# Early expert loads, output weights by rows, and four fine first pieces in a one-core decoder layer

## What was changed

Piece 2 is issued between chunks 14 and 15, piece 3 between 16 and 17, piece 4 between 18 and 19. Pieces 2 and 3 trade slots, and the split x (high and low) shares one slot. The two chunks of `w_out` are rows 0 to 511 and rows 512 to 1023 with all columns; all four output tiles take the first chunk, then all four the second. Fine pieces at the start are four. Square sums and products of the second norm are shared out anew between ScalarE and VectorE.

```diff
-FIRST_SLOT_OF = [(10, 6, 5, 8, 7, 2, 0, 3, 1, 4, 9)[n % DEPTH] for n in range(EP * PAIR_CHUNKS)]
+FIRST_SLOT_OF = [(10, 6, 8, 5, 7, 2, 0, 3, 1, 4, 9)[n % DEPTH] for n in range(EP * PAIR_CHUNKS)]
-FINE_TO = 2
+FINE_TO = 4
+        xnH = place("xnH", LOW_X * SLOT + SLOT // 2, [P, DC, T])
-        xnH = place("xnH", ROWS[1] * ROW, [P, DC, T])
         def wait_mix_chunk_used(eng, n):
-            b, before_ = use(U_O + 2 + n - CH_O if n >= CH_O else U_X + 2 * n + 1)
+            if n == CH_O:
+                eng.wait_ge(out_half, 1)
+                return
+            b, before_ = use(U_O + 3 if n > CH_O else U_X + 2 * n + 1)
             eng.wait_ge(full[b], before_ + 1)
         def wait_mix_half_used(eng, n, h):
-            if CH_V <= n < CH_V + 2:
+            if CH_V <= n < CH_V + 2 or n >= CH_O - 2:
                 wait_mix_chunk_used(eng, n)
...
-            for first, w in ((CH_AP, w_attn_proj), (CH_RP, w_rec_proj), (CH_O, w_out)):
-                for j in range(2):
-                    mix_chunk(first + j, w[0][:, j * NB:(j + 1) * NB])
-
+            mix_chunk(CH_AP, w_attn_proj[0][:, 0:NB])
+            sp_.wait_ge(attn_ready, PAIRS)
+            next_expert_load(3)
+            load_biases(sp_, slice(0, 2))
+            mix_chunk(CH_AP + 1, w_attn_proj[0][:, NB:D])
+            mix_chunk(CH_RP, w_rec_proj[0][:, 0:NB])
             wait_mix_chunk_used(sp_, CH_AP - 1)
             next_expert_load(4)
-            wait_mix_chunk_used(sp_, CH_AP + 1)
-            load_biases(sp_, slice(0, 2))
-            next_expert_load(5)
+            mix_chunk(CH_RP + 1, w_rec_proj[0][:, NB:D])
+            for j in range(2):
+                n = CH_O + j
+                wait_mix_chunk_used(sp_, n - RAW)
+                sp_.dma_start(chunk(n).rearrange("p k n -> p (k n)").rearrange("p (k n) -> p k n", k=4),
+                              w_out[0][j * NB:(j + 1) * NB, :].rearrange("(k p) n -> p k n", p=P)) \
+                   .then_inc(slot_full[n % RAW], 16)
+                if j == 0:
+                    wait_mix_chunk_used(sp_, CH_AP + 1)
+                    next_expert_load(5)
             wait_mix_chunk_used(sp_, CH_RP + 1)
             next_expert_load(6)
             wait_mix_chunk_used(sp_, CH_O)
...
-            for n in range(4):
-                t, half = n // 2, n % 2
-                b, before_ = use(U_O + n)
-                for h in range(2):
-                    split(2 * (CH_O + half) + h)
-                pe.wait_ge(free[b], before_)
-                last = token_rows(bank[b], (mergedH, mergedL), t, CH_O + half, merged_ready,
-                                  transposed_meanwhile if n == 3 else None)
-                last.then_inc(full[b], 1)
+            for part in range(2):
+                for n in range(4):
+                    t, half = n // 2, n % 2
+                    b, before_ = use(U_O + n)
+                    if part == 0:
+                        pe.wait_ge(free[b], before_)
+                    elif n == 3:
+                        transposed2(0, 0)
+                        transposed2(0, 1)
+                    for j in range(4):
+                        k = 4 * part + j
+                        if n == 0 and j % 2 == 0:
+                            pe.wait_ge(merged_ready, k // 2 + 1)
+                            split(2 * (CH_O + part) + j // 2)
+                        if part == 1 and n == 3 and j == 3:
+                            transposed2(1, 0)
+                        w = [c.rearrange("p k n -> p (k n)")[:, j * D + half * NB:j * D + (half + 1) * NB]
+                             for c in (w_high(CH_O + part), w_low(CH_O + part))]
+                        last = mm3(bank[b][:, :], (mergedH[:, k, t * P:(t + 1) * P], mergedL[:, k, t * P:(t + 1) * P]),
+                                   w, start=(k == 0), stop=(k == DC - 1))
+                    if part == 1:
+                        last.then_inc(full[b], 1)
+                if part == 0:
+                    last.then_inc(out_half, 1)
...
@@ vector engine, after the output stage
             mean_square(0)
+            dve.wait_ge(rw_in, 16)
+            v.tensor_tensor(rw, rw, pvT[:, PV_N2:PV_N2 + DC].unsqueeze(2).to_broadcast([P, DC, E]), ALU.mult) \
+             .then_inc(rw_ready, 1)
             inv_rms(1, 0)
+            x1(1, 0)
             dve.wait_ge(norms_in, 16)
             for h in range(2):
                 xn2_out(0, h)
-            x1(1, 0)
-            x1_square(1, 0)
-            xn2_product(0)
...
             x1(1, 1)
+            xn2_product(0)
+            dve.wait_ge(square_by_scalar, 2)
+            mean_square(1)
             xn2_product(1)
-            dve.wait_ge(square_by_scalar, 1)
-            mean_square(1)
             choose(0)
```

More of the change, by code:

```diff
@@ L251, in build @@
         logits_full, pos_full = sem("logits_full"), sem("pos_full")
+        out_half = sem("out_half")
         hidden_full, y_full = sem("hidden_full"), sem("y_full")
@@ L342, in half_cols, with half_chunk @@
             return slice(u % 2 * 2 * P, (u % 2 + 1) * 2 * P)
+        def half_chunk(chunk_, u, parts=slice(0, 2)):
+            if u // 2 < CH_O:
+                k = slice(parts.start * DC // 2, parts.stop * DC // 2)
+                return chunk_[:, k, half_cols(u)]
+            k = slice(u % 2 * 2 + parts.start, u % 2 * 2 + parts.stop)
+            return chunk_.rearrange("p k n -> p (k n)").rearrange("p (k n) -> p k n", k=4)[:, k, :]
         HALF_CHUNKS = 2 * MIX_CHUNKS
@@ L1091, in split_high @@
                     return
-                n, c = u // 2, half_cols(u)
+                n = u // 2
                 if u == 0:
@@ L1099, in split_high @@
                 for part in parts:
-                    k = slice(part * DC // 2, (part + 1) * DC // 2)
-                    fn(w_high(n)[:, k, c], chunk(n)[:, k, c], ACT.Copy).then_inc(high, 1)
+                    k = slice(part, part + 1)
+                    fn(half_chunk(w_high(n), u, k), half_chunk(chunk(n), u, k), ACT.Copy).then_inc(high, 1)
             act.wait_ge(pvT_ready, 1)
@@ L1257, in xn2T_out, with square_of_second @@
                    ACT.Copy).then_inc(free[b], 1)
+            def square_of_second(h):
+                b, before_ = use(U_O + 2 + h)
+                act.wait_ge(free[b], before_ + 1)
+                fn(bank[5][:, :], xs[:, 1, h * NB:(h + 1) * NB], ACT.Square,
+                   accum_out=sumsq[:, 1, h:h + 1]).then_inc(square_by_scalar, 1)
             root(1, 0)
@@ L1261, in _ @@
             xn2T_out(0, 1)
+            square_of_second(0)
             xn2T_out(1, 0)
-            b, before_ = use(U_O + 3)
-            act.wait_ge(free[b], before_ + 1)
-            fn(bank[5][:, :], xs[:, 1, NB:D], ACT.Square, accum_out=sumsq[:, 1, 1:2]).then_inc(square_by_scalar, 1)
+            act.wait_ge(square_by_scalar, 1)
+            square_of_second(1)
             root(1, 1)
@@ L1391, in low @@
                 dve.wait_ge(high, 2 * u + 2)
-                n, c = u // 2, half_cols(u)
-                v.tensor_tensor(w_low(n)[:, :, c], chunk(n)[:, :, c], w_high(n)[:, :, c], ALU.subtract) \
+                n = u // 2
+                v.tensor_tensor(half_chunk(w_low(n), u), half_chunk(chunk(n), u), half_chunk(w_high(n), u), ALU.subtract) \
                  .then_inc(low_ready, 1)
@@ L1624, in _ @@
                 xn2_out(0, h)
-            x1(1, 0)
-            x1_square(1, 0)
-            xn2_product(0)
-            dve.wait_ge(rw_in, 16)
-            v.tensor_tensor(rw, rw, pvT[:, PV_N2:PV_N2 + DC].unsqueeze(2).to_broadcast([P, DC, E]), ALU.mult) \
-             .then_inc(rw_ready, 1)
             dve.wait_ge(rb_in, 16)
             x1(1, 1)
+            xn2_product(0)
+            dve.wait_ge(square_by_scalar, 2)
+            mean_square(1)
             xn2_product(1)
-            dve.wait_ge(square_by_scalar, 1)
-            mean_square(1)
             choose(0)
```

## What the kernel has to compute

```python
xn = rmsnorm(x, norm1_scale)
proj = xn @ w_in                      # 1024 -> 7184: q, k, v, forget logits, x_rec, y_rec, gate logits
attn = forgetting_attention(q, k, v, log_sigmoid(f_logit + f_bias))
rec = rg_lru(causal_dwconv(x_rec)) * gelu(y_rec)
merged = g_attn * (attn @ w_attn_proj) + g_rec * (rec @ w_rec_proj)
x = x + merged @ w_out
xn = rmsnorm(x, norm2_scale)
# top 4 of 32 experts by softmax of xn @ router_w + router_b
# each expert: clamped_swiglu(xn @ w1[e] + b1[e]) @ w2[e] + b2[e];  w1 1024x2048, w2 1024x1024
x = x + sum over the 4 chosen experts of gate * expert(xn)
return rmsnorm(x, final_norm_scale)
```

## Baseline

| what | before |
|---|---|
| device time, median of 3 runs | 1214.08 us (1213.46 to 1214.23) |
| profiled execution: its time / its span | 1214.08 us / 1212.3 us |
| TensorE busy | 1125.0 us (93%) |
| VectorE / ScalarE / GpSimd busy | 395.1 / 269.9 / 73.8 us |
| read from HBM | 447.87 MB, 370 GB/s over the span |
| DMA share, GB/s, 190 to 200 us | 0.10, 33 |
| DMA share, GB/s, 210 to 220 us | 0.60, 211 |
| DMA share, GB/s, 230 to 240 us | 0.56, 201 |

### One profiled run, no edit

One profiled execution on the slowest core, in us unless ns is written; L12 is line 12 of the kernel. 1 busy time (PEld: TensorE's weight loads), 2 busy tenths in 40 slices (PEclk: granted clock), 3 DMA queues, 4 the chain that ended last, 5 costly groups with the idle time before them and its releaser, 6 DMA issues.

```text
span 1212.3 us, 14542 instructions
## 1 busy us (share of the span) xinstructions
PE 1125.0 (93%) x6023; PEld 602.2 (50%) x6024; DVE 395.1 (33%) x686; ACT 269.9 (22%) x453; POOL 73.8 (6%) x69
## 2 busy tenths in 40 slices
PE   6999999999999999998898988898898989898997
PEld 5998999986434344343434343433343434343432
DVE  5997765665221222111111111111111122121212
ACT  6566665333101021110101010101010102020102
POOL 1000014200000000000000000000000000000000
PEclk9999999999999999999999999999999999999999
DMA  8536354589999999999999999999999999999995
GB/s 264 209 140 250 112 194 142 207 364 376 426 425 428 427 427 425 428 426 429 426 429 426 428 426 429 427 426 427 427 427 427 427 426 427 427 428 427 427 422 210
DMA packets 56655, 449.86 MB, mean 371 GB/s; under 512 B 8176, under 2 KB 10320, under 8 KB 30992
## 3 DMA queue, kind: packets, MB, share of 16 engines
q1 hardware_dynamic: 54976, 447.74, 89.0%
q10 hardware_dynamic: 1616, 1.20, 0.3%
HBM read 447.87 MB, written 1.05 MB: 370 GB/s over the span
## 4 chain that ended last, share of the span: by engine, by line
issue 78%; PE 17%; POOL 2%; DVE 1%; ACT 1%; DMA 0%; POOLq 0%; ACTq 0%; SPq 0%; DVEq 0%
PE bank L649 4%; PE bank L651 4%; PE bank L650 4%; POOL arena L632 2%; PE bank L1022 1%; PE bank L718 1%; PE bank L760 0%; PE bank L770 0%; PE bank L782 0%; PE bank L680 0%; DMA arena<-in_x 0%; PE bank L668 0%; PE bank L755 0%; DVE arena L1359 0%; POOL recL L614 0%
## 5 line engine op out<-in xcount | busy, mean ns | idle before, releaser
L963 PE MATMUL bank<-ring,arena 128*64 128x512 f32 x1168 | 349.2, 606 | 35.7 <-DMA ring<-in_moe_w 24.2
L963 PE MATMUL bank<-arena 128*64 128x512 f32 x880 | 285.7, 609 | 25.7 <-DMA arena<-in_moe_w 15.5
L963 PEld LDWEIGHTS bank<-ring,arena 128*64 128x64 f32 x1168 | 111.4, 139 | 193.8 <-issue 193.7
L963 PEld LDWEIGHTS bank<-arena 128*64 128x64 f32 x880 | 90.7, 140 | 149.8 <-issue 149.5
L1022 PE MATMUL bank<-arena 128*64 128x512 f32 x544 | 161.7, 597 | 0.0
L1022 PE MATMUL bank<-ring,arena 128*64 128x512 f32 x480 | 147.5, 597 | 0.0
L1303 ACT ACTIVATE arena<-arena 128x512 f32<-128x512 f32 x32 | 20.2, 630 | 525.7 <-DVE arena L1742 525.7
L1764 DVE SCALAR_TENSOR_TENSOR yL<-bank,slot_gate,yH 128x512 fp32r<-128x512 f32 x31 | 23.3, 751 | 288.6 <-ACT yH L1318 288.6
L649 PE MATMUL bank<-xnH,high_w 128*128 128x256 f32 x384 | 111.4, 290 | 0.0
L650 PE MATMUL bank<-xnL,high_w 128*128 128x256 f32 x384 | 108.6, 283 | 0.0
L651 PE MATMUL bank<-xnH,low_w 128*128 128x256 f32 x384 | 108.6, 283 | 0.0
(11 more groups left out here) (246 smaller groups left out, 1084.3 us busy)
## 6 DMA issues: line engine op xcount, KB each, us to landing
ring<-in_moe_w SPq DMA_DIRECT2D x103, 2048.0 KB, 40.9
arena<-in_moe_w SPq DMA_DIRECT2D x89, 2048.0 KB, 40.8
ring<-in_w_in SPq DMA_DIRECT2D x13, 2048.0 KB, 8.2
ring<-in_w_attn_proj SPq DMA_DIRECT2D x2, 2048.0 KB, 7.9
ring<-in_w_rec_proj SPq DMA_DIRECT2D x2, 2048.0 KB, 7.8
ring<-in_w_out SPq DMA_DIRECT2D x2, 2048.0 KB, 8.3
ring<-in_w_in SPq DMA_DIRECT2D x2, 1024.0 KB, 7.0
arena<-in_x SPq DMA_DIRECT2D x2, 512.0 KB, 4.2
```

The source lines that it names most:

```text
L963: last = mm(H[b][s, :], xgT[:, k, s], w[e][:, b * NB:(b + 1) * NB], start=False, stop=(k == W1_CHUNKS - 1))
```

## Timing with the edit

The kernel needs nearly the same time, 0.22% less.

| | before | changed |
|---|---|---|
| device time, median of 19 runs each | 1214.08 us | 1211.69 us |
| lowest to highest | 1213.39 to 1214.90 | 1209.56 to 1213.23 |
| ratio of the times | | 0.9978 (95%: 0.9971 to 0.9984) |
| profiled execution: its time / its span | 1214.08 / 1212.3 us | 1210.75 / 1208.9 us |
| DMA share, GB/s, 190 to 200 us | 0.10, 33 | 0.63, 241 |

The medians differ by 2.4 us, 0.20%; the ratio in the table is that of the means (1211.43 to 1214.07 us), 0.22% less. Two things beside the median matter. The fastest run gained 3.8 us (1213.39 to 1209.56), and the changed kernel's runs are spread over 3.7 us where those of before lie within 1.5. The profiled execution of the changed kernel is a good one, 0.9 us under its median, and its gain over the profiled one of before is 3.3 us.

The account below looks back on a forecast made before the run. The prediction took the load queue's unbroken run of expert pieces as the bound: 5 us to gain at piece 8, of which 4.2 are kept at piece 19, giving 1209.9 us, range 1208.0 to 1212.6.

Parts of the forecast that it names:

- What sets the end: Load queue from 400 to 1000 us: 192 expert pieces of 4.91 us each set the end; TensorE only follows.
- The early loads: Mixer gaps, about 195, 211 and 234 us: pieces 2, 3 and 4 go where the queue has time to spare.
- The first pair takes part of it back: First pair: piece 19, due at 334.0 us, gets its slot near 335, so not all of 5 us arrives.
- The slack of before: Piece 19 in the kernel before: slot free at 336.6 us, piece moving only at 339.2.
- The sum: Start of the unbroken run plus pieces still to come: 5 us to gain at piece 8, 4.2 kept at piece 19.
- 4.2 us are kept: At piece 19: slot free near 335 us, before moving at 339.2, if the first pair starts 1 to 2 us earlier.
- bound for a pair that starts no earlier: At piece 19: only 2.6 us are kept if the first pair starts no earlier than before.
- The strongest way to be slower: Norm and routing chain exposed: first pair 5 us later, piece 19 2.4 us late, 1216.5 us; chance of slower 0.06.

Follow-up runs that it names:

- the padded run: The kernel before with 11 matmuls of zeros by ones added after row group 4 of the first pair: 1215.37 us.

## Looking back

### Why the prediction was right, and which term was too large

**What sets the end.** The prediction took the 192 expert pieces as the bound and put the gain at the start of their unbroken run. That held: a piece leaves sixteen landing marks in the trace, and from piece 20 to piece 191 the first marks are 4.90 us apart in both kernels. With three quarters of the output stage needed to free the first output chunk, pieces 6 and 7 left at 275.4 us; with the chunk holding rows instead of columns they left at 267.7, and piece 8 at 280.19 us, forecast for 280. The main cause of the faster time is this release after half the stage together with the early loads: the first mark of piece 8 came 4.8 us earlier, where 5 were forecast. Neither did it alone. The early loads alone took 1215.24 us against 1214.09, as the queue then only waited longer (a share of 0.30 instead of 0.74 from 270 to 280 us). The rows in halves with the loads late took 1224.65, but that run was spoilt by a wait for the router weights (next paragraph), so it does not show what the rows in halves are worth by themselves. The new sharing of the norm's work was not run apart from the rest.

**The early loads.** The prediction counted them as pieces taken out of a late stretch, in a gap that costs nothing. That they also keep the transfer engines free for the router weights at 264 us was not seen in it. Those 128 KB landed in 3.9 us with the early loads, and in 22.1 with the loads put back late, where VectorE then waited 11.08 us and TensorE 8.58.

**The first pair takes part of it back.** Right as a mechanism: the prediction had the slot of piece 19, which the first pair's work frees, free near 335 us, and it was free at 334.9; 0.6 us of the stream were lost there and 0.2 at piece 15. With 11 matmuls of zeros added in the first pair the changed kernel became 2.5 us slower, and the kernel before only 1.3, as it had slack; with 3.5 us of work left out there the changed kernel fell to 1209.88. The slack of before was overrated: 2.6 us by the slot's release against an even row of issues, 1.4 by the padded run (slot 2.9 us later, landing 1.5 later), whose stream broke twice, by 0.6 us ahead of piece 15 and by 0.6 ahead of piece 19. The sum looked at piece 19 alone. In the changed kernel with the same matmuls the stream stood still for 3.6 us ahead of piece 15 and for 0.3 ahead of piece 19, so piece 15 had hardly any slack either.

**The mis-sized term is "4.2 us are kept".** The measured gain is 2.4 us; 1211.69 us lay within the range of 1208.0 to 1212.6, but not at its middle of 1209.9. In the profiled executions 4.0 us were kept at piece 19 and 3.3 at the end, and the profiled execution of the changed kernel is 0.9 us faster than its median. So 0.2 us of the difference were gone by piece 19, and what else the sum lacked is in two parts:

- The larger one, 0.9 us, lies between the profiled execution and the median, and its cause is argued, not shown. The sum let the first pair start 1 to 2 us earlier. The profiled execution did (290.36 against 292.02 us). But in three of the four other traces with the new output stage the granted clock is 0.50 for 3.4 us from 284.3 to 284.6 us on, and there the pair begins at 291.64, 291.86 and 291.88; the fourth, with the loads late, has a longer stretch of 17 us that begins inside its idle time. None of the three traces with the old output stage (before, before padded, early loads alone) has one there. The prediction's own bound for a pair that starts no earlier was 2.6 us, near what the median shows. The mean granted clocks of the 19 runs agree: the five fastest (1209.56 to 1210.27 us) have 0.990 to 0.992, and of the seven slowest (1211.90 to 1213.23) six have 0.982 to 0.988 and one 0.990. One such stretch takes 0.0014 off the mean (half of 3.4 us in 1209). But a mean does not say where in the run the clock fell. And the new output stage is not needed for a wide spread: with the early loads alone, old stage, no such stretch in its trace, ten runs are spread over 3.5 us, the fastest at 0.992 and the three slowest at 0.986 and 0.987. The 25 runs of the kernel before beside it are spread over 1.8 us and show no such relation.
- The smaller one, 0.7 us, goes between piece 19 and the end. The sum took the sixteen transfer engines as one. The first landing marks keep their 4.0 us to piece 191; the last marks, for which TensorE waits, keep 3.5. How far apart the sixteen marks end up differs from trace to trace (7.0 to 8.8 us at piece 191 in the eight traces, the changed kernel's being the widest), so that this part belongs to the change is not shown.

**The strongest way to be slower**, a late norm and routing chain that starts the first pair 5 us later, did not come in the changed kernel (its new wait is 0.79 us). With the early loads undone the first pair did start late, 14.8 us, but by way of the router weights.

### What to carry to other kernels

Where a stream of weights sets the end, ask which buffer's release starts its unbroken stretch, and by which order of the work ahead that release comes sooner; loads put into idle time gain nothing while the next ones wait for the same release. When slack is taken out of the path, work that had been hidden becomes dear: look at every slot that the work hands back, not only at the last, and at the spread of the runs, not only at the profiled one. A small load that a serial chain needs can be held up by large transfers on another queue (3.9 us here against 22.1): see what is under way when it is issued.

### What the runs showed of the hardware

**TensorE's clock fell for 3.4 us in a well-filled stretch, in some traces and not in others.** From 256 to 284 us the new output stage has no wait of TensorE until the 0.79 us that end near 283.7. In three of the four traces in which the stage ran through, the granted clock is 0.50 (1.2 instead of 2.4 GHz) for 3.4 us, beginning about 1 us behind that wait; in the fourth it stays at 1.00. The old stage has waits of 1.21 to 2.30 us and of 0.59 us, and no such stretch there in its three traces. Stretches of the same length come again in the expert part of all eight traces, five to eight of them between 550 and 1135 us, in the kernel before too. What sets them off was not tested.

**A piece is only as early as the slowest of sixteen engines.** The first and the last of a piece's sixteen landing marks in the trace, as time between them and as gain of the changed kernel over before, both in us from the start of the span:

```
piece   spread before   spread changed   gain, first mark   gain, last mark
18      2.1 us          2.0 us           4.6 us             4.8 us
19      2.3             2.3              4.0                4.0
20      2.2             3.0              4.0                3.3
54      3.7             3.2              4.1                4.6
100     5.0             5.1              4.0                4.0
120     6.1             6.9              4.0                3.3
190     8.3             8.8              4.1                3.5
```

The first mark keeps its 4.0 us to the end. The gain of the last mark, for which TensorE waits, moves between 2.3 and 4.6 us on the way and is 3.5 at the end. The spread itself grows from 2 to over 8 us in both kernels, and to 7.0 to 8.3 in the other six traces. It shows at the end of the stream too, where the DMA share runs down over more than one stretch (the last piece's first and last marks are at 1188.8 and 1197.0 us before, at 1184.7 and 1193.5 in the changed kernel); before and then changed:

```profile
1180.00:1190.00 10.00, 9.75 (x42) 3.45 (x40) 3.06 (x5) 3.50 (x6) 2.68 (x2) 1.00 1.01 418
1190.00:1200.00 10.00, 10.00 (x46) 3.20 (x44) 0.00 (x0) 0.45 (x1) 0.00 (x0) 1.00 0.46 193
```
```profile
1180.00:1190.00 10.00, 9.75 (x41) 3.27 (x40) 0.64 (x1) 2.36 (x4) 0.00 (x0) 1.00 0.93 382
1190.00:1200.00 10.00, 10.00 (x42) 3.56 (x40) 2.56 (x4) 1.61 (x4) 0.00 (x0) 1.00 0.13 55
```

The Trainium skill, "DMA: Bandwidth & Descriptors", section "Why a DMA increments its semaphore by 16 and not by 1", says that the engines of one transfer finish independently; these traces agree and give 8.2 and 8.8 us for it at the last piece. The page of the profile lists 50 packets of instructions, 0.82 MB, in both kernels; whether it is they that hold single engines up was not tested.
